# Feed-forward up-projections by seven block products in place of eight, on one core

### Which function is being tuned?

```python
def _layer_norm(x, g, b, eps=1e-5):
    mu = jnp.mean(xf, -1, keepdims=True)
    var = jnp.mean(jnp.square(xf - mu), -1, keepdims=True)
    return ((xf - mu) * lax.rsqrt(var + eps) * g + b).astype(x.dtype)

def _swiglu(x, w1, w3, w2):
    return (jax.nn.silu(x @ w1) * (x @ w3)) @ w2

    x = _layer_norm(ALPHA * x + h, p['ln1_g'][l], p['ln1_b'][l])
    x = _layer_norm(ALPHA * x + _swiglu(x, p['w1'][l], p['w3'][l], p['w2'][l]), p['ln2_g'][l], p['ln2_b'][l])
```

### Which lines change?

The weights of a pair are seen as a 2x2 block matrix: gate and value rows by first and second half of the features (A11, A12, A21, A22, quarters of 128x512). The activations are one as well: halves of the features (K4 = 4 groups) by halves of the columns (TH = 546): B11, B21, B12, B22. Eight block products become seven products of sums, after the first pair, which still has eight. The four sums of activations (T1 to T4) are made once a layer; the sums of weights are made for each pair, on POOL; the recombining is made on DVE and ACT. A block product is 4 feature groups by 3 matmuls by 2 pieces of 274 and 272 columns, across two adjacent banks (`half_chunks`): 24 matmuls.

The casts to the high part go from POOL to ACT. Operands have three slots (SLH, SLL) of 512 columns, and the raw quarters four (RAWQ):

```diff
+D_F1 = D_INC + N_RING - AT_INC
+TH = TP // 2
+K4 = KT // 2
+Q4 = K4 * P
+HC = (274, TH - 274)
+AT_HC = 512 - HC[0]
+N_PAIR = FT
+PAIR, W2U = 7, 4
...
+        def half_chunks(b):
+            return ((PSF[:, b * 512 + AT_HC:(b + 1) * 512], slice(0, HC[0])),
+                    (PSF[:, (b + 1) * 512:(b + 1) * 512 + HC[1]], slice(HC[0], TH)))
...
+            def quarter(n, q, loads_free=None):
+                if loads_free is not None:
+                    sp.wait_ge(op_ready, loads_free)
+                sp.dma_start(RAWQ[q][:, :], wst[bass.ds(n, 1), :, (q % 2) * Q4:(q % 2 + 1) * Q4]
+                             .rearrange("a p n -> (a p) n")).then_inc(raw_loaded[q], 16)
+
+            def pair_loads(n, ready):
+                quarter(n + 1, 2, ready)
+                quarter(n, 1, ready + 1)
+                sp.wait_ge(op_ready, ready + 2)
+                sp.sem_inc(pool_turn, 1)
+                quarter(n, 0)
+                quarter(n + 1, 3, ready + 3)
...
+            def low_part(lo, raw, hi, ready):
+                pool.wait_ge(op_hi, ready)
+                pool.tensor_tensor(lo[:, :], raw[:, :], hi[:, :].bitcast(F32), ALU.subtract).then_inc(op_ready, 1)
+
+            def pair_operands(slot, ready, loads, sums):
+                pool.wait_ge(raw_loaded[2], loads(2))
+                pool.wait_ge(raw_loaded[3], loads(3))
+                pool.wait_ge(op_ready, ready - 1)
+                pool.tensor_tensor(TS[:, :], RAWQ[2][:, :], RAWQ[3][:, :], ALU.add).then_inc(op_sum, 1)
+                pool.wait_ge(raw_loaded[0], loads(0))
+                pool.wait_ge(op_sum, sums + 1)
+                pool.tensor_tensor(TS[:, :], TS[:, :], RAWQ[0][:, :], ALU.subtract).then_inc(op_sum, 1)
+                s = [(slot + j) % 3 for j in range(PAIR)]
+                low_part(SLL[s[0]], RAWQ[0], SLH[s[0]], ready)
+                pool.tensor_tensor(RAWQ[2][:, :], RAWQ[0][:, :], RAWQ[2][:, :], ALU.subtract).then_inc(op_sum, 1)
+                low_part(SLL[s[1]], TS, SLH[s[1]], ready + 1)
+                low_part(SLL[s[2]], RAWQ[2], SLH[s[2]], ready + 2)
+                pool.wait_ge(op_ready, ready + 1)
+                pool.tensor_tensor(RAWQ[0][:, :], TS[:, :], RAWQ[0][:, :], ALU.add).then_inc(op_sum, 1)
+                pool.wait_ge(raw_loaded[1], loads(1))
+                pool.wait_ge(op_sum, sums + 4)
+                pool.tensor_tensor(TS[:, :], TS[:, :], RAWQ[1][:, :], ALU.subtract).then_inc(op_sum, 1)
+                low_part(SLL[s[3]], RAWQ[1], SLH[s[3]], ready + 3)
+                low_part(SLL[s[4]], RAWQ[0], SLH[s[4]], ready + 4)
+                low_part(SLL[s[5]], RAWQ[3], SLH[s[5]], ready + 5)
+                low_part(SLL[s[6]], TS, SLH[s[6]], ready + 6)
+
```

```diff
+                def product(name, w, b, fresh, by_k=None):
+                    for k in range(K4):
+                        if by_k is not None:
+                            pe.wait_ge(xo_lo, by_k + k + 1)
+                        for wt, x in ((w[0], XOH[name]), (w[0], XOL[name]), (w[1], XOH[name])):
+                            for out, at in half_chunks(b):
+                                mm = pe.matmul(out, wt[:, k * P:(k + 1) * P], x[:, k, at],
+                                               start=fresh and k == 0 and wt is w[0] and x is XOH[name],
+                                               stop=k == K4 - 1 and wt is w[1], skip_group_check=True)
+                                if freed[0]:
+                                    mm.then_inc(op_free, freed[0])
+                                    freed[0] = 0
+                    mm.then_inc(m_full, 1)
+
+                def slot(u):
+                    return SLH[u % 3], SLL[u % 3]
...
+                def first_pair():
+                    a11, a21, a12, a22 = slot(0), slot(1), slot(2), (X4H, X4L)
+                    pe.wait_ge(op_ready, r0 + 1)
+                    product("B11", a11, 0, True, by_k=x0)
+                    pe.wait_ge(op_ready, r0 + 2)
+                    product("B11", a21, 2, True)
+                    pe.wait_ge(op_ready, r0 + 3)
+                    pe.wait_ge(xo_lo, x0 + 2 * K4)
+                    product("B21", a12, 0, False)
+                    pe.wait_ge(op_ready, r0 + 4)
+                    product("B21", a22, 2, False)
+                    half_var(0)
+                    pe.wait_ge(xo_lo, x0 + 3 * K4 + 1)
+                    pe.wait_ge(wn_cent, CENTRES[L] + 4)
+                    product("B12", a11, 4, True)
+                    freed[0] += 1
+                    pe.wait_ge(m_copied, c0 + 1)
+                    product("B12", a21, 0, True)
+                    freed[0] += 1
+                    half_var(1)
+                    pe.wait_ge(xo_lo, x0 + 4 * K4 + 2)
+                    product("B22", a12, 4, False)
+                    freed[0] += 1
+                    product("B22", a22, 0, False)
+                    freed[0] += 1
+
+                def pair(u, ready, before, own, copied, first=False):
+                    if first:
+                        pe.wait_ge(m_copied, c0 + 4)
+                    else:
+                        pe.wait_ge(evac, before + 3)
+                    pe.wait_ge(op_ready, ready)
+                    product("B11", slot(u), 0, True)
+                    freed[0] += 1
+                    if first:
+                        pe.wait_ge(xo_lo, x0 + 4 * K4 + 4)
+                    else:
+                        pe.wait_ge(evac, before + 8)
+                    pe.wait_ge(op_ready, ready + 1)
+                    product("T2", slot(u + 1), 2, True)
+                    freed[0] += 1
+                    if not first:
+                        pe.wait_ge(evac, before + 6)
+                    pe.wait_ge(op_ready, ready + 2)
+                    product("T3", slot(u + 2), 4, True)
+                    freed[0] += 1
+                    pe.wait_ge(m_copied, copied)
+                    pe.wait_ge(op_ready, ready + 3)
+                    product("B21", slot(u + 3), 0, False)
+                    freed[0] += 1
+                    pe.wait_ge(evac, own + 1)
+                    if first:
+                        pe.wait_ge(xo_lo, x0 + 4 * K4 + 5)
+                    pe.wait_ge(op_ready, ready + 4)
+                    product("T1", slot(u + 4), 2, True)
+                    freed[0] += 1
+                    pe.wait_ge(evac, own + 2)
+                    if first:
+                        pe.wait_ge(xo_lo, x0 + 4 * K4 + 6)
+                    pe.wait_ge(op_ready, ready + 5)
+                    product("T4", slot(u + 5), 4, False)
+                    freed[0] += 1
+                    pe.wait_ge(evac, own + 4)
+                    pe.wait_ge(op_ready, ready + 6)
+                    product("B22", slot(u + 6), 2, False)
+                    freed[0] += 1
```

```diff
+                def copy_first(products, q_before, n_before):
+                    act.wait_ge(ht_done[q_before], n_before)
+                    act.wait_ge(m_full, products)
+                    act.activation(A1[:, HALVES[1]], half_bank(0), ACT.Copy).then_inc(m_copied, 1)
...
+                def round_of(it, following, after=None):
+                    n = it + h0
+                    for x in range(PAIR + W2U + PAIR):
+                        if x == 0:
+                            silu(1, n, it * 18 + (e0 - 7))
+                        if x + 3 < PAIR + W2U + PAIR:
+                            high(it, x + 3)
+                        else:
+                            following(x + 3 - PAIR - W2U - PAIR)
+                        if x == 0:
+                            copy_first(it * 14 + (f0 + 2), 1, n)
+                            hidden_high(1, n)
+                        if x == PAIR:
+                            silu(0, n + 1, it * 18 + (e0 + 2))
+                        if x == PAIR + W2U:
+                            copy_first(it * 14 + (f0 + 9), 0, n + 1)
+                            hidden_high(0, n + 1)
+                        if after:
+                            after(x)
```

```diff
+                def second_sum(own, copied, products):
+                    dve.wait_ge(m_copied, copied)
+                    dve.wait_ge(m_full, products + 1)
+                    a = A1[:, HALVES[1]]
+                    dve.tensor_tensor(a, a, half_bank(2), ALU.add).then_inc(evac, 1)
+
+                def third_sum(own, products):
+                    dve.wait_ge(m_full, products + 2)
+                    dve.wait_ge(evac, own + 1)
+                    dve.tensor_tensor(A3[:, HALVES[1]], A1[:, HALVES[1]], half_bank(4), ALU.add).then_inc(evac, 1)
+
+                def results_of(own, products, between=None):
+                    dve.wait_ge(m_full, products + 3)
+                    dve.tensor_tensor(A1[:, HALVES[0]], half_bank(0), RSF[:, HALVES[0]], ALU.mult).then_inc(evac, 1)
+                    dve.wait_ge(m_full, products + 4)
+                    dve.wait_ge(evac, own + 2)
+                    a = A3[:, HALVES[1]]
```

(129 more changed lines are left out.)

603 lines of the change are left out of this document (417 added, 186 removed).

### What did one profiled run look like?

One profiled execution on the slowest core, in us unless ns is written; L12 is line 12 of the kernel. 1 busy time (PEld: TensorE's weight loads), 2 busy tenths in 40 slices (PEclk: granted clock), 3 DMA queues, 4 the chain that ended last, 5 costly groups with the idle time before them and its releaser, 6 DMA issues. The chain is left out here.

```text
span 2889.5 us, 38073 instructions
## 1 busy us (share of the span) xinstructions
PE 2654.0 (92%) x15157; PEld 2454.4 (85%) x15157; DVE 1435.0 (50%) x2154; ACT 510.1 (18%) x734; POOL 785.1 (27%) x489
## 2 busy tenths in 40 slices
PE   8995767899898999999999979798999999999995
PEld 8995445566697999999999979788999999999983
DVE  5999565666337433333333367555633333333335
ACT  3022442333304100000000021222200000000003
POOL 4445220000122322222222243221322222222221
PEclk9998878999999999999999989899999999999997
DMA  4118700000210111111111110110111111111101
GB/s 156 66 37 194 255 17 1 1 1 1 99 44 30 44 44 44 40 40 43 44 44 44 44 37 30 45 37 30 37 44 44 44 44 44 44 44 44 44 7 62
DMA packets 75268, 144.98 MB, mean 50 GB/s; under 512 B 26478, under 2 KB 44142, under 8 KB 75118
## 3 DMA queue, kind: packets, MB, share of 16 engines
q1 hardware_dynamic: 55230, 124.96, 13.3%
q10 hardware_dynamic: 16880, 11.54, 1.3%
q0 software_dynamic: 3072, 7.35, 1.0%
HBM read 134.88 MB, written 13.07 MB: 51 GB/s over the span
## 5 line engine op out<-in xcount | busy, mean ns | idle before, releaser
L667 PE MATMUL PS<-XH,WH 128*128 128x364 f32 x3048 | 681.6, 332 | 49.8 <-DVE XL L1507 13.5
L578 POOL CAST WH<-RAW 128x1024 fp32r<-128x1024 f32 x174 | 204.0, 1172 | 1888.3 <-PE PS L667 1313.6
L667 PE MATMUL PS<-XL,WH 128*128 128x364 f32 x3048 | 677.9, 331 | 0.0
L667 PE MATMUL PS<-XH,WL 128*128 128x364 f32 x3048 | 677.3, 330 | 0.0
L667 PEld LDWEIGHTS PS<-XH,WH 128*128 128x128 f32 x3048 | 535.2, 190 | 52.5 <-issue 26.0
L667 PEld LDWEIGHTS PS<-XL,WH 128*128 128x128 f32 x3048 | 535.4, 190 | 0.0
L667 PEld LDWEIGHTS PS<-XH,WL 128*128 128x128 f32 x3048 | 534.6, 190 | 0.0
L580 POOL TENSOR_TENSOR WL<-RAW,WH 128x1024 fp32r<-128x1024 f32 x174 | 459.7, 2642 | 13.9
L648 PE MATMUL PS<-HH,WH 128*128 128x364 f32 x1056 | 354.4, 336 | 29.4 <-DVE Y L1977 15.2
L1977 DVE TENSOR_TENSOR Y<-Y,PS 128x364 f32<-128x364 f32 x480 | 254.1, 533 | 214.7 <-PE PS L653 209.7
L653 PE MATMUL PS<-HL,WH 128*128 128x364 f32 x1056 | 348.2, 330 | 0.0
(11 more groups left out here) (300 smaller groups left out, 2393.1 us busy)
## 6 DMA issues: line engine op xcount, KB each, us to landing
RAW<-wst SPq DMA_DIRECT2D x174, 512.0 KB, 3.2
XRAW<-xT SPq DMA_DIRECT2D x8, 546.0 KB, 10.7
Y<-xT SPq DMA_DIRECT2D x8, 546.0 KB, 7.3
yT<-Y ACTq DMA_DIRECT2D x3, 1456.0 KB, 9.7
KVP<-cache POOLq DMA_DIRECT2D x32, 128.0 KB, 4.1
KVP<-cache SPq DMA_DIRECT2D x32, 128.0 KB, 4.1
win_old<-win_past SPq DMA_DIRECT2D x1, 4032.0 KB, 17.7
CWK<-cw_k SPq DMA_DIRECT2D x4, 512.0 KB, 7.5
```

The lines of the kernel that those rows point to most:

```text
L578: pool.tensor_copy(WH[:, s, :], RAW[:, s, :]).then_inc(hi_done, 1)
L667: mm = pe.matmul(PS[:, 3 * bank_set + c, 0:CH], w, x[:, k, c * CH:(c + 1) * CH], start=(q == 0 and w is hi and x is XH), stop=(q == len(ks ...
```

### How long did it take before?

| | us |
|---|---|
| median of 3 runs (lowest, highest) | 2890.3 (2889.4, 2891.78) |
| the profiled execution's own time | 2891.15 |
| span of its trace | 2889.5 |
| PE busy in the span | 2654.0 |
| DVE busy | 1435.0 |
| POOL busy | 785.1 |
| ACT busy | 510.1 |

### What did the forecast say?

PE's matmul stream was taken to set the time in some 1460 of 2889 us. The sum: 2891.15 - 126 - 3.5 - 6 + 13 + 44 + 3 + 4 + 2 = 2821.7, less 0.85, 2821 us; range 2780 to 2870.

### Did it help?

Change in run time: -3.0%.

The changed kernel takes 2801.9 us (median of 4 runs, 2801.5 to 2806.2), the kernel before 2891.0 us beside it; the ratio is 0.9699, 95% interval 0.9686 to 0.9712. The profiled execution took 2801.79 us, with a span of 2799.0 (before 2889.5), at a mean granted clock of 0.956 (before 0.961). The prediction said 2821, in a range of 2780 to 2870.

What follows compares the result with a forecast made beforehand.

Steps and rivals of the forecast that it cites:

- the likeliest case: Whole kernel: the forecast of 2821 us itself, with its own range of 2795 to 2848; chance 0.65.
- The seven products: Pairs of up tiles: seven block products for eight, 3.0 us less in each of 42 pairs, -126 us (-97 to -128).
- the rival built on counts: Up-projections: weight loads keep matmuls 0.1667 us apart whatever their columns, +168 for -126, about 3116 us; chance 0.03.
- Operands in the steady rounds: Feed-forward rounds: POOL and DVE exclude each other, PE idles 0.65 us a round for late operands, +13 us (0 to +60).
- the first rival: Rounds and heads: exclusions cost nothing, the heads +14, giving 2768 us; chance 0.12 for 2765 to 2790.
- The start of each down-projection: First sums of a down-projection: two shorter evacuations leave 0.5 us of wait for 1.0, -6 us over 20 rounds.
- The heads: First centring to first down-projection of each layer: DVE's longer list adds 22 us a layer, +44 us (+14 to +86).
- The trims: Down-projections, input tiles, output projections and pooling products: 7,600 fewer columns at 0.46 ns, -3.5 us.
- The last hidden tile: Ahead of each layer's last down-projection: two evacuations and the silu follow the last product, 1.5 us a layer, +3 us.
- The clock term: Heads: two or three stalls of 3 to 7 us in each bring the lower clock, +4 us (0 to +8).
- POOL's first low parts: POOL's first four low parts meet DVE's sums of rows, +2 us (0 to +3).
- The ring's first loads: Last down-projection: its 24 us cover the loads' 3.2 us and POOL's splitting, so they cost nothing.

### Why was the prediction right, and where its steps missed?

The time came out 19 us below the 2821 forecast, inside the range, by the likeliest case. Step by step:

- **The seven products, -126: mis-sized.** The spacing is 0.127 us, halfway between the two bounds (0.125 by columns, 0.129). 24.02 to 21.33 a pair over 42 pairs is -113. The step that failed is scaling the 166.7 ns by columns: the split at 290 and 256 shows the 8 ns of each matmul. The forecast had read its spacings from single rows, printed to 0.01 us, which can't show 8 ns: it took 0.24 us at 512 columns, and the 122 matmuls of 512 columns at L997 in the same trace are 0.233 us apart in the mean. The Trainium skill, page "TensorE: Matmul & The Clock Gate", section "Back-to-back issue gap", has 81 and 131 ns at 128 and 512 columns, a far flatter line; this stream did not follow it, and the rival built on counts (3116 us) is out.
- **Operands in the steady rounds, +13: nothing.** PE was idle for 0.03 of 67 us. The exclusion is there, as forecast: of DVE's three scalings with two SBUF inputs, those at L2440 and L2447 have means of 1.19 and 1.17 us where the read out of PSUM at L2438 keeps 0.72; the third, at L2452, keeps 0.735. The failed step is the overrun of 1 us, taken from lone times of POOL and DVE added up; with five more operations that sum asked for 75 us a round, and 71.6 were measured. The margin is 1.0 us at the tightest operand, as the two further operations showed. These two errors, 13 us each way, cancel by luck: two pairs took 42.66 us where two of 21.0 and the 0.65 make 42.65. The round of 66.93 us lies inside the forecast 66.5 to 68, but in the rounds the first rival, that all of it hides, was right about the operands.
- **The start of each down-projection, -6: the wrong place.** Measured were 0.71 to 0.78 us a round, some -15 in 20 rounds, of which the trims there have 1.8 (192 columns a round at 0.46 ns). The forecast laid the whole 1.0 us to the start and the read-out there. Only 0.35 us of it is at the start, and that stayed (0.29 after). The rest stood behind the seventh sum, where the change takes the gating away; the run with that alone shows it. This part of the diff was not costed.
- **The heads, +22 each: right in kind, 4 too high.** They came out at +17.6 and +18.7, with 108.3 and 109.2 us against 112. DVE was busy for 97 us where the list with its 15 us of exclusion made 100, and idle for 11 where 12 were taken. The extra product shows that PE is hidden there. The runs with more and fewer operations on POOL show that the head follows, for the most part, the length of DVE's rows in the changed kernel; with DVE's list 10 to 13 us shorter, only half came back.
- **The trims, -3.5**, were measured at 4.3 (1.4 to 6.6). **The last hidden tile, +1.5 a layer**: the distance between the last up-product and the down-projection's first matmul grew from 5.79 to 6.87 us, so +1.1, with the clock at 0.50 behind it as before. The clock term, +4, and that of POOL's first low parts, +2, can't be told from the heads that contain them: with them the forecast for both heads was 50 us, and 36 were measured.
- **The ring's first loads, nothing: 2 us.** They are asked for only behind the last hidden tile of the first layer. POOL waits for the first, splits it, and only then makes the sums of rows that the mean of the next normalisation wants from PE:

```profile
1635.21 1.04 POOL L726 CAST WH<-RAW 128x1024 fp32r<-128x1024 f32 x1 [5.43 <-DMA RAW<-wst]
...
1645.94 0.57 PE L937 MATMUL PS<-A,ONESD 128*128 128x364 f32 x1 [1.90 <-POOL A L742]
```

The kernel before has no such wait of PE: from the start of that last down-projection to this matmul it takes 12.5 us, the changed kernel 14.7. In the second layer, where no such load follows, the two take 12.45 and 12.35. The forecast had looked at the time that PE's down-projection gives and not at what stands behind the splitting in POOL's queue. Up to the second layer's centring the two kernels differ by 1.1 us only; the trims in that stretch give part of it back.

Summed from the two traces: products -113, down-projections and trims some -16, heads +36 with their cheaper pairs taken out, last tiles +2, which is -91 of the -90.5; the ring's 2 and the other trims are about equal. The time lies 19 us below the forecast mainly because the heads, with the two small terms inside them, cost 14 us less and the down-projections 9 us less than their terms said.

### What carries over to other kernels?

Before saving work on the bound engine, write down the list of the engine that must feed or empty it at each seam, and the one or two tightest operands: over the pairs POOL had a fifth of its time free (33.1 us busy of 42.7), and one product had 1.0 us. Look through a diff for reorderings that come with it and cost them by themselves; here one is worth 17 to 20 us alone, beside 89 for the whole. Where an engine's list sets a stretch, take work off it: moving instructions gave nothing in two runs. But count what its neighbour's rows do then, as of 10 to 13 us only half came back.

### What did the runs show of the hardware that was not expected?

A matmul of this kind (one 128x128 load of weights each, at the full clock) costs some 8 ns besides 0.435 ns a column between 256 and 364 columns. In GpSimd's rows a subtraction of 512 columns takes 1.28 us alone and up to 4.22 us beside one long VectorE instruction with two SBUF inputs. In the changed kernel a VectorE copy of 8 columns ahead of the first centring took 0.96 us in each layer (from 867.17 and 1948.24 us), and both times it ended 0.03 us behind a GpSimd subtraction that had begun before it; where it stands behind the centring, with no GpSimd instruction beside it, it took 0.18 us. So a copy, with one input only, waited for GpSimd as well, as far as these places show.
